# Delta rule: work of the next pair of heads placed inside the state part of the running pair

### What does this kernel compute?

```python
def chunk_gated_delta_rule(q, k, v, g, beta):
    b, s, h, dk = q.shape
    dv = v.shape[-1]
    c = GDN_CHUNK
    n = s // c

    def to_chunks(t):
        t = t.reshape((b, n, c, h) + t.shape[3:])
        return jnp.moveaxis(t, (1, 3), (0, 2))

    q = to_chunks(q * dk ** -0.5)
    k = to_chunks(k)
    v = to_chunks(v)
    beta = to_chunks(beta)
    g = jnp.cumsum(to_chunks(g), axis=-1)
    tril = jnp.tril(jnp.ones((c, c), bool))
    strict = jnp.tril(jnp.ones((c, c), bool), -1)
    gdiff = jnp.where(tril, g[..., :, None] - g[..., None, :], 0.0)
    decay = jnp.where(tril, jnp.exp(gdiff), 0.0)
    k_beta = k * beta[..., None]
    lower = jnp.where(strict, jnp.einsum('nbhcd,nbhed->nbhce', k_beta, k) * decay, 0.0)
    rhs = jnp.concatenate([v * beta[..., None], k_beta * jnp.exp(g)[..., None]], -1)
    sol = lax.linalg.triangular_solve(lower, rhs, left_side=True, lower=True, unit_diagonal=True)
    u, w = sol[..., :dv], sol[..., dv:]

    def step(state, inp):
        q_i, k_i, u_i, w_i, g_i, decay_i = inp
        v_new = u_i - jnp.einsum('bhcd,bhde->bhce', w_i, state)
        attn = jnp.einsum('bhcd,bhed->bhce', q_i, k_i) * decay_i
        o = (jnp.einsum('bhcd,bhde->bhce', q_i * jnp.exp(g_i)[..., None], state)
             + jnp.einsum('bhce,bhef->bhcf', attn, v_new))
        g_last = g_i[..., -1:]
        state = (state * jnp.exp(g_last)[..., None]
                 + jnp.einsum('bhcd,bhce->bhde', k_i * jnp.exp(g_last - g_i)[..., None], v_new))
        return state, o

    state0 = jnp.zeros((b, h, dk, dv), jnp.float32)
    _, o = lax.scan(step, state0, (q, k, u, w, g, decay))
    return jnp.moveaxis(o, (0, 2), (1, 3)).reshape(b, s, h, dv)

def gated_deltanet(h, w_in, conv_w, a_log, dt_bias, norm_g, w_out):
    b, s, _ = h.shape
    proj = h @ w_in
    qkv, z, b_logit, a_logit = jnp.split(
        proj, [2 * GDN_QK + GDN_V, 2 * GDN_QK + 2 * GDN_V, 2 * GDN_QK + 2 * GDN_V + GDN_HEADS], -1)
    qkv = jax.nn.silu(causal_depthwise_conv(qkv, conv_w))
    q, k, v = jnp.split(qkv, [GDN_QK, 2 * GDN_QK], -1)
    q = l2_normalize(q.reshape(b, s, GDN_HEADS, GDN_DK))
    k = l2_normalize(k.reshape(b, s, GDN_HEADS, GDN_DK))
    v = v.reshape(b, s, GDN_HEADS, GDN_DV).astype(jnp.float32)
    beta = jax.nn.sigmoid(b_logit.astype(jnp.float32))
    g = -jnp.exp(a_log.astype(jnp.float32)) * jax.nn.softplus(a_logit.astype(jnp.float32) + dt_bias.astype(jnp.float32))
    o = chunk_gated_delta_rule(q, k, v, g, beta)
    o = rms_norm(o, norm_g) * jax.nn.silu(z.reshape(b, s, GDN_HEADS, GDN_DV).astype(jnp.float32))
    return o.reshape(b, s, GDN_V).astype(h.dtype) @ w_out
```

### Which lines change?

The steps of `row`, `gap`, `dec`, `expRow`, `decM`, `kk`, `L0`, `L`, `knat`, `vnat` and `LT` of round i + 1 are issued within and behind the state part of round i; only round 0 has them ahead. `qk` and `decT` stay in their own round but now stand between the products of the chain. The copies `kS` and `vS` are gone: the products read `qkvT` itself. `vb` is made by ScalarE, in 4 operations a head, where VectorE made it in one. `kbg`, `kdec`, `qg`, `UO` and `attnT` move on VectorE to places between the chain's steps. The waits of ScalarE on all counters at the start of a round are gone. The banks are named by a table that rotates each round: in the state part, `v`, `s` and `o` have one bank each and the next round's first steps share the fourth and later free ones. `W2`, `wT` and `UD` have tiles of their own.

```diff
-    def __init__(self, names, heads):
-        self.names, self.heads = names.split(), heads
-        assert len(set(self.names)) == len(self.names)
+    def __init__(self, first, each, last, rounds, heads):
+
+        names = [(0, name) for name in first.split()]
+        for i in range(rounds):
+            for name in (each if i < rounds - 1 else last).split():
+                names.append((i + 1, name[:-1]) if name.endswith("+") else (i, name))
+        self.at, self.heads = {step: n for n, step in enumerate(names)}, heads
+        assert len(self.at) == len(names)
 
     def after(self, i, name, j):
-        return i * (len(self.names) * self.heads) + self.names.index(name) * self.heads + j + 2
-
-    def rounds(self, i):
-
-        return i * (len(self.names) * self.heads) + 1
+        return self.at[i, name] * self.heads + j + 2
+
+    def all(self):
+        return len(self.at) * self.heads + 1
...
     H, C = GDN_HEADS, TT
-    PE_STEPS = Steps("row kk knat vnat qk decT LT L2 U2 Y1 L4 U4 Y2 L8 Y3 YT N NT W0 N2 N2T W1 N4T W2 wT "
-                     + " ".join(f"v{n} s{n} o{n}" for n in range(C)), G)
-    ACT_STEPS = Steps("gB kS vS dec expRow decMT U L2 L4 L8 YT N N2 N4T wT " + " ".join(f"v{n} o{n}" for n in range(C)), G)
-    DVE_STEPS = Steps("gap decM qg kbg kdec vb L0 L attnT LD UD UO Y0 U2 Y1 U4 Y2 Y3 NT W0 N2T W1 W2 "
-                      + " ".join(f"s{n}" for n in range(C)), G)
+    ROUNDS = H // G
+    PE_CHAIN = "L2 U2 Y1 L4 U4 qk decT Y2 L8 Y3 YT N NT W0 N2 N2T W1 N4T W2 wT "
+    PE_STEPS = Steps("row kk knat vnat LT", PE_CHAIN + "v0 row+ s0 o0 v1 s1 o1 v2 kk+ s2 o2 v3 o3 knat+ vnat+ LT+",
+                     PE_CHAIN + "v0 s0 o0 v1 s1 o1 v2 s2 o2 v3 o3", ROUNDS, G)
+    ACT_CHAIN = "U vb L2 L4 decMT L8 YT N N2 N4T wT "
+    ACT_STEPS = Steps("gB dec expRow", ACT_CHAIN + "gB+ v0 v1 o0 dec+ expRow+ v2 o1 v3 o2 o3",
+                      ACT_CHAIN + "v0 v1 o0 v2 o1 v3 o2 o3", ROUNDS, G)
+    DVE_CHAIN = "LD UD kbg kdec Y0 U2 Y1 qg U4 UO Y2 attnT Y3 NT W0 N2T W1 W2 "
+    DVE_STEPS = Steps("gap decM L0 L", DVE_CHAIN + "s0 gap+ s1 decM+ s2 L0+ L+", DVE_CHAIN + "s0 s1 s2", ROUNDS, G)
+    PLACE = dict(row="d", kk="d", knat="a", vnat="b", LT="d", L2="c", U2="d", Y1="a", L4="b", U4="c", qk="d", decT="a", Y2="b", L8="c", Y3="d",
+                 YT="a", N="b", NT="c", W0="d", N2="a", N2T="b", W1="c", N4T="d", W2="a", wT="b")
+    PLACE_AFTER = dict(v="a", s="b", o="c")
+    banks_of = [dict(a=0, b=1, c=2, d=3)]
+    for i in range(ROUNDS):
+        was = banks_of[-1]
+        banks_of.append(dict(a=was["c"], b=was["d"], c=was["b"], d=was["a"]))
     with Stage(nc, name) as s:
-        names = ("gB kS vS gap decM qg kbg kdec vb L attnT decMT LD U UO Y0 Y1 Y2 Y3 L2 U2 expRow vnew").split()
+        names = "gB gap decM qg kbg kdec vb L attnT decMT LD U UD UO Y0 Y1 Y2 Y3 L2 U2 expRow vnew W2 wT".split()
         b = {n: [s.sb(f"{n}{j}", [P, C, P]) for j in range(G)] for n in names}
 
         for new, old in (("L4", "LD"), ("U4", "expRow"), ("L8", "gap"), ("YT", "gB"), ("N", "L"), ("NT", "decM"),
-                         ("W0", "Y0"), ("N2", "L2"), ("N2T", "U2"), ("W1", "Y1"), ("N4T", "Y2"), ("W2", "kS"), ("wT", "decMT")):
+                         ("W0", "Y0"), ("N2", "L2"), ("N2T", "U2"), ("W1", "Y1"), ("N4T", "Y2")):
             b[new] = b[old]
-        UD = [s.sb(f"UD{j}", [P, C, P]) for j in range(G)]
-        b["UD"] = UD
         state = [s.sb(f"state{j}", [P, P]) for j in range(G)]
         grow, squares = s.sb("grow", [P, P]), [s.sb(f"squares{j}", [P, P]) for j in range(G)]
         load, gained, gated = s.sem("load"), s.sem("gained"), s.sem("gated")
...
-            return bank[j][PE_STEPS.names.index(step) % len(bank[j])]
+        def ps(i, step, j):
+
+            if step in PLACE_AFTER:
+                return bank[j][banks_of[i + 1][PLACE_AFTER[step]]]
+            return bank[j][banks_of[i][PLACE[step]]]
+
+        def part(i, step, n, j):
+
+            return ps(i, step, j)[:, n, :]
+
+        def of(m):
+            return lambda j, n: b[m][j][:, n, :]
 
         with s.block() as block:
...
+                def columns(i, part):
+                    return lambda j, n: qkvT[:, i * G + j + part * H, n * P:(n + 1) * P]
+
+                def row(i):
+                    each(i, "row", of("gB"), lambda j, n: c["upper"][:], acts=["gB"])
+
+                def kk(i):
+                    each(i, "kk", columns(i, 1), columns(i, 1), acts=["expRow"], dves=["gap"])
+
+                def knat(i):
+                    turn(i, "knat", columns(i, 1))
+
+                def vnat(i):
+                    turn(i, "vnat", columns(i, 2))
+
+                def lower_turned(i):
+                    turn(i, "LT", of("L"), dves=["L"])
+
+                def system(i):
+                    if i:
...
-                        return lambda j, n: b[m][j][:, n, :]
-
-                    each("row", of("gB"), lambda j, n: c["upper"][:], acts=["gB"])
-                    each("kk", of("kS"), of("kS"), acts=["kS"])
-                    turn("knat", of("kS"))
-                    turn("vnat", of("vS"), acts=["vS"])
-                    each("qk", of("kS"), lambda j, n: qkvT[:, bass.ds(i * G + j, 1), n * P:(n + 1) * P],
-                         acts=["expRow"], dves=["gap"])
-                    turn("decT", of("decM"), dves=["L0"])
-                    turn("LT", of("L"), dves=["L", "kdec"])
-                    each("L2", of("UD"), of("LD"), dves=["UD", "vb"])
-                    each("U2", of("LD"), of("UD"), dves=["attnT"])
-                    each("Y1", of("L2"), of("Y0"), acts=["L2", "decMT"], dves=["Y0"])
...
-                            nc.tensor.matmul(ps(f"o{n}", j)[:, 0, :], b["attnT"][j][:, n, :], b["vnew"][j][:, n, :],
-                                             start=(n == 0), stop=True).then_inc(pe_done, 1)
+                            from_act(i - 1, f"o{C - 1}", j)
+                    each(i, "L2", of("UD"), of("LD"), dves=["UD"])
+                    each(i, "U2", of("LD"), of("UD"))
+                    each(i, "Y1", of("L2"), of("Y0"), acts=["L2"], dves=["Y0"])
+                    each(i, "L4", of("U2"), of("L2"), dves=["U2"])
+                    each(i, "U4", of("L2"), of("U2"))
+                    each(i, "qk", columns(i, 1), columns(i, 0))
+                    turn(i, "decT", of("decM"), dves=["Y1"])
+                    each(i, "Y2", of("L4"), of("Y1"), acts=["L4"])
+                    each(i, "L8", of("U4"), of("L4"), dves=["U4"])
+                    each(i, "Y3", of("L8"), of("Y2"), acts=["L8"], dves=["attnT"])
+                    turn(i, "YT", of("Y3"), dves=["Y3"])
+                    each(i, "N", of("YT"), of("UO"), acts=["YT"])
+                    each(i, "NT", of("UO"), of("YT"))
+                    each(i, "W0", of("NT"), of("Y3"), dves=["NT"])
+                    each(i, "N2", of("NT"), of("N"), acts=["N"])
+                    each(i, "N2T", of("N"), of("NT"))
+                    each(i, "W1", of("N2T"), of("W0"), dves=["N2T"])
+                    each(i, "N4T", of("N2"), of("N2T"), acts=["N2"])
+                    each(i, "W2", of("N4T"), of("W1"), acts=["N4T"], dves=["W1"])
+                    each(i, "wT", of("kbg"), of("W2"), dves=["W2"])
+
+                def new_values(i, n):
...
+
+                        new = part(i, "v", n, j)
+                        last = nc.tensor.matmul(new, b["W2"][j][:, n, :], b["vb"][j][:, n, :], start=True, stop=(n == 0))
+                        if n:
+                            from_act(i, "wT", j)
+                            from_dve(i, f"s{n - 1}", j)
+                            last = nc.tensor.matmul(new, b["wT"][j][:, n, :], state[j][:], start=False, stop=True)
+                        last.then_inc(pe_done, 1)
+
+                def carry(i, n):
+                    for j in range(G):
+                        from_act(i, f"v{n}", j)
+                        nc.tensor.matmul(part(i, "s", n, j), b["kdec"][j][:, n, :], b["vnew"][j][:, n, :],
+                                         start=True, stop=True).then_inc(pe_done, 1)
+
+                def outputs(i, n):
+                    for j in range(G):
+                        from_act(i, f"v{n}", j)
+                        if n:
+                            from_act(i, f"o{n - 1}", j)
+                            nc.tensor.matmul(part(i, "o", n, j), b["qg"][j][:, n, :], state[j][:], start=True, stop=False)
+                        nc.tensor.matmul(part(i, "o", n, j), b["attnT"][j][:, n, :], b["vnew"][j][:, n, :],
+                                         start=(n == 0), stop=True).then_inc(pe_done, 1)
+
+                row(0)
+                kk(0)
+                knat(0)
+                vnat(0)
+                lower_turned(0)
+                for i in range(ROUNDS):
+                    more = i + 1 < ROUNDS
+                    system(i)
+                    new_values(i, 0)
+                    if more:
+                        row(i + 1)
```

(176 more changed lines are left out.)

152 lines of the change are left out of this document (34 added, 118 removed).

### What does the profiler show before the change?

One profiled execution on the slowest core, in us unless ns is written; L12 is line 12 of the kernel. 1 busy time (PEld: TensorE's weight loads), 2 busy tenths in 40 slices (PEclk: granted clock), 3 DMA queues, 4 the chain that ended last, 5 costly groups with the idle time before them and its releaser, 6 DMA issues. The chain is left out here.

```text
span 2366.1 us, 29857 instructions; the slowest of 8 cores (2331.4 to 2366.1 us)
## 1 busy us (share of the span) xinstructions
PE 2072.5 (88%) x10899; PEld 1762.4 (74%) x10899; DVE 1546.9 (65%) x3344; ACT 815.3 (34%) x1473; POOL 592.6 (25%) x412
## 2 busy tenths in 40 slices
PE   6999688878898999999999969999999976986775
PEld 5877488878788999999999957777777764565332
DVE  3540755543589987688688548787787874436854
ACT  2223233332223564465366323333333332310000
POOL 2441100013320132133023334342233401002440
PEclk8999899989899999999999989999999997965898
DMA  4330000011424789989988999999999948047996
GB/s 126 89 89 19 2 1 1 1 53 38 116 80 139 245 289 283 287 282 297 292 280 290 294 283 314 321 312 323 321 312 326 324 146 273 6 125 274 335 334 233
DMA packets 227713, 482.35 MB, mean 204 GB/s; under 512 B 19152, under 2 KB 149680, under 8 KB 219120
## 3 DMA queue, kind: packets, MB, share of 16 engines
q1 hardware_dynamic: 129488, 235.57, 31.5%
q0 software_dynamic: 46224, 201.87, 26.1%
q10 hardware_dynamic: 51856, 43.00, 5.9%
HBM read 436.07 MB, written 44.30 MB: 203 GB/s over the span
## 5 line engine op out<-in xcount | busy, mean ns | idle before, releaser
L1921 PE MATMUL p0f_block_ps<-p0f_hTh,p0f_block_h 128*128 128x384 f32 (+1 forms) x1152 | 404.0, 351 | 28.9 <-DVE p0f_block_l L1910 11.6
L1921 PE MATMUL p0f_block_ps<-p0f_hTl,p0f_block_h 128*128 128x384 f32 (+1 forms) x1152 | 395.6, 343 | 0.0
L1921 PE MATMUL p0f_block_ps<-p0f_hTh,p0f_block_l 128*128 128x384 f32 (+1 forms) x1152 | 395.5, 343 | 0.0
L1965 POOL DMA_INDIRECT p0e_v_rows<-in_v_dram,p0h_ids x128 | 195.9, 1530 | 345.6 <-DVE trunk_h L1973 324.5
L1941 POOL DMA_INDIRECT p0f_u_rows<-in_u_dram,p0h_ids x128 | 155.1, 1212 | 502.9 <-DVE p0f_u_rows L1948 423.4
L2314 PE MATMUL p0e_ops<-p0e_vh,p0e_acth 128*128 128x512 f32 x768 | 242.1, 397 | 39.7 <-DVE p0e_actl L2344 39.4
L1921 PEld LDWEIGHTS p0f_block_ps<-p0f_hTh,p0f_block_h 128*128 128x128 f32 x1152 | 219.3, 190 | 39.9 <-issue 20.5
L2314 PE MATMUL p0e_ops<-p0e_vl,p0e_acth 128*128 128x512 f32 x768 | 238.9, 392 | 0.0
L2314 PE MATMUL p0e_ops<-p0e_vh,p0e_actl 128*128 128x512 f32 x768 | 238.3, 392 | 0.0
L1921 PEld LDWEIGHTS p0f_block_ps<-p0f_hTh,p0f_block_l 128*128 128x128 f32 x1152 | 218.6, 190 | 5.2
L1921 PEld LDWEIGHTS p0f_block_ps<-p0f_hTl,p0f_block_h 128*128 128x128 f32 x1152 | 218.9, 190 | 4.6
(11 more groups left out here) (506 smaller groups left out, 3778.8 us busy)
## 6 DMA issues: line engine op xcount, KB each, us to landing
p0f_block<-in_uT_dram SPq DMA_DIRECT2D x128, 512.0 KB
p0e_v<-in_v_dram SPq DMA_DIRECT2D x84, 512.0 KB
early<-p0f_gel ACTq DMA_DIRECT2D x128, 192.0 KB
p0h_spare<-in_v_dram SPq DMA_DIRECT2D x44, 512.0 KB
gdnp_raw<-in_a_w_in_dram SPq DMA_DIRECT2D x16, 1024.0 KB, 6.0
gates<-p0h_yard ACTq DMA_DIRECT2D x32, 512.0 KB, 8.5
p0h_spare<-gates SPq DMA_DIRECT2D x128, 128.0 KB
p0h_spare<-early SPq DMA_DIRECT2D x64, 192.0 KB
```

What stands on the lines that cost most here:

```text
L1921: last = self.nc.tensor.matmul(self.bank[r % 2][:, 0:cols], w[:, k, :], x[:, k, 0:cols], start=(k == 0 and m == 0), stop=(k == KC - 1 and ...
L1965: self.nc.gpsimd.indirect_dma_start(self.rows[i % self.RING][:], None, self.v_tab, bass.IndirectOffsetOnAxis(ap=self.ids[:, i:i + 1], axis ...
```

### How fast was the old version?

| what | value |
|---|---|
| median of 3 timed runs | 2528.36 us |
| lowest and highest of them | 2390.93 and 2530.35 us |
| time of the profiled execution | 2367.82 us |
| its span on the slowest core (all cores: 2331.4 to 2366.1 us) | 2366.1 us |
| mean granted TensorE clock of the cores | 0.932 to 0.940 |
| busy over the span: PE, DVE, ACT, POOL | 88%, 65%, 34%, 25% |

### Did it help?

The edit saved 1.4% of the run time.

| | before | changed |
|---|---|---|
| median of 5 timed runs | 2392.21 us | 2357.73 us |
| lowest and highest | 2389.96 and 2530.35 | 2352.64 and 2398.84 |
| time of the profiled execution | 2367.82 us | 2357.73 us |
| span of its slowest core | 2366.1 us | 2356.0 us |
| stage of the delta rule, mean of 8 cores | 254.7 us | 225.6 us |

The ratio is 0.9855, 95% interval 0.983 to 0.988: 28.7 to 40.7 us less. Two of the three runs behind the first table's median of 2528.36 us fell in a slower state of the chip, which the ratio leaves out; over five runs the median is 2392.21. The stage is taken on each core from its first `gB` copy to ScalarE's first table load of the next stage (260.25 to 514.22 on core 0 before, 263.16 to 489.34 on core 1 changed).

The account below looks back on a forecast made before the run. VectorE was taken to pace each round's first part, PE the chain. Later rounds win 8.4 us each, 25 over three, round one 2: about 27 us off 2528, so 2501 us, range 2345 to 2512.

Parts of the forecast that it names:

- the time of 2501 us: Whole kernel: about 27 us, or 1.1%, taken off 2528 us, all of it in the delta rule.
- within 2%: Whole kernel: time changed by no more than 2% either way, chance 0.86.
- The forecast per later round: Delta rule, three later rounds: 16.50 us vanish, 9.6 come back, the clock returns 1 to 2; 8.4 us won a round.
- The first part of a round vanishes as a part of its own: Three later rounds, ahead of the chain: the 16.50 us in which VectorE sets the pace vanish as a separate part.
- `qk` and `decT` add 2.7 us to the chain: Chain of products on PE: the two moved steps lengthen it by 2.7 us.
- The clock gives back 1 to 2 us: PE in later rounds: hardly resting before the chain, it gets a higher granted clock, worth 1 to 2 us a round.
- `row` and `kk` cost 2.6 us in the state part: State part on PE: the two products add 3.6 us, of which an estimated 1 us fills PE's waits.
- `knat`, `vnat`, `LT` and the gap to `L2` cost 4.3 us: Behind the state part: the three steps take 2.6 us, and from LT over U to UD a gap of 1.7.
- Round one wins 2 us: Round one: qg, kbg, kdec, vb leave the way to the chain, slow decM stays, qk and decT added; 2 us won.
- The way to the other side: State part: VectorE's gap, ScalarE's exponentials and single banks cost 3 us in each of 12 chunks; kernel 9 us slower, 2537 us.

### Why was the prediction right in its sum and wrong in its time?

**The cause of the gain.** The change made the stage of the delta rule 29 us shorter (254.7 to 225.6 us, mean of the cores), and profiled on one chip with the kernel before, the whole execution went from 2387.19 to 2358.05 us. A later round went from 61.74 to 53.27 us, since TensorE no longer waits ahead of its chain of products for decays and a lower system that are made one after the other: they are made during the state part of the round before. Two halves make it. With only the new order of steps (`qk`, `decT`, `attnT`, `qg`, `kbg`, `kdec` and `UO` between the steps of the chain, `vb` on ScalarE, no copies of k and v) and the next round's first steps behind the state part, the stage took 245.0 us: 9.7 us gained. With only the overlap, the other steps where they were, it took 240.5 us: 14.2 gained. Together they give 29.1, about 5 more than the sum. The way from the last `o` product to `L2` was 17.52 us before, 13.45 with the order alone, 9.08 with the overlap alone, and 4.06 with both: 4.07 and 8.44 us less apart, 13.46 together, so 0.95 us a round of the extra gain lie there. Another 0.8 a round lie in the state part, where each half alone pays the same wait for the one PSUM bank of `o`, and both together pay it once. Over three rounds that is about 5 us. The overlap is the larger half: 14.2 us by itself, and 19.4 on top of the new order.

**The step that failed: the time of 2501 us.** The prediction took 27 us off the measured median of 2528.36 us. Two of the three runs behind that median took 2528 and 2530 us and the third 2390.93; over five runs three lie from 2389.96 to 2392.21, their median is 2392.21 us, and the changed kernel's is 2357.73. So the forecast time lay above that of the kernel before, though a gain was forecast. The range from 2345 to 2512 us held the measured time only because it reached from one level of the runs to the other, and was several times as wide as the change. The profiled execution of 2367.82 us with its span of 2366.1 stood beside the median and agreed with the lowest run within 1%; the saving had to be taken off there or off the lowest run of 2390.93, for 2341 to 2364 us.

**The forecast gain.** Forecast were 27 us, 1.1%. Measured were 34.5 us (28.7 to 40.7) in the first timing, 29.4 of 2376.72 in a second, and 29 in the stage; "within 2%" was right. The forecast per later round was 8.4 us, and the measured one 61.74 - 53.27 = 8.47. Its terms:

- The first part of a round vanishes as a part of its own, 16.50 us: right as to the mechanism, too low as to the size. The 16.50 us were counted from the `gB` copy; from the start of the last `o` product to that copy lay 1.02 us more, which the prediction had left in the state part and which the change removes as well. From product to product the piece went from 17.52 to 4.06 us.
- `qk` and `decT` add 2.7 us to the chain: right. From the start of `qk` to the step behind `decT` it is 346.17 - 343.51 = 2.66 us.
- The clock gives back 1 to 2 us: right in the later rounds, 1.7. The start of `L2` lay 3.57 us ahead of that of `U2` before and 1.86 with the change. Before, PE waited ahead of `L2` and went through only 16 instructions in the chain's first 3.50 us at a granted clock of 0.50, which is 1.2 GHz, the lower of its two levels (1.2 and 2.4). The change went through 31 there, at 1.00. The Trainium skill (TensorE: Matmul & The Clock Gate, What's actually happening) has it that the default state is the throttled one and that activity releases it; by that rule, the trace agrees.
- `row` and `kk` cost 2.6 us in the state part (3.6 of products, of which 1 would fill waits): too low, and this is the term of the gain that was furthest off. The state part grew from 9.98 to 14.03 us, by 4.05. With the new order alone it is 10.77 us with nothing put into it: 0.8 us are there without the two products, since the last `o` products wait 0.87 us until ScalarE has emptied the single bank of `o`. On ScalarE that copy stands behind the `vnew` copy of the last chunk; whether the bank or this order is to blame was not taken apart. The sum put this wait at nothing, though the prediction named the single banks as a way to lose. The two products add the other 3.26 us, so they filled 0.3 us of waits and not 1; `row` itself waits 0.74 us for the `gB` copy.
- `knat`, `vnat`, `LT` and the gap to `L2` cost 4.3 us: a little too high, 4.06. PE waits 1.06 us for `UD`.
- Round one wins 2 us: too low. In the mean of the cores, from the first `gB` copy to the first `v`, it went from 57.45 to 52.63 us, by 4.8. The way to `L2` became 8.2 us shorter and the chain 3.4 longer, of which `qk` and `decT` are 2.7. The rest is the clock, which in round one went the other way. Before, the chain of round one began at full clock on 5 of the 8 cores, and with the change on 2. On the slowest core of each trace, before and then changed:

```profile
284.48:287.98 3.50, 3.50 (x31) 3.50 (x32) 3.47 (x6) 1.17 (x2) 0.00 (x0) 1.00 0.00 0
279.12:282.62 3.50, 3.50 (x16) 3.50 (x17) 3.50 (x6) 2.59 (x9) 0.00 (x0) 0.50 0.00 0
```

In the mean of the cores the three later rounds give 25.1 us of the 29.1, round one gives 4.8, and the last state part costs the 0.8 of the `o` bank.

The sum was right partly by luck. In a later round the state part cost 1.45 us more than forecast, and the 1.02 us ahead of the `gB` copy, which the prediction had not counted as won, made up for most of that; the gap and the clock gave the rest.

**The way to the other side.** It was feared that `gap` and the two exponentials stand ahead of the steps that carry the state, 3 us a chunk. The whole state part grew by 4 us in 4 chunks, 1 us each, and most of that is the two products themselves. `gap` (2.15 us on VectorE) does stand between `s0` and `s1`, but PE had `v1`, `s1` and `o1` to do meanwhile, and VectorE then waited another 0.59 us for `o1`.

**What lies behind the stage.** In the first pair of traces two stages of the first expert layer, `p0f` and `p0e`, which stream their tables from HBM, took 1335 us with the change and 1316 before, as if most of the gain were given back. Profiled on one chip they took 1330 with it and 1333 before. The gain stays.

### What carries over to other kernels?

When a serial part that waits on its own results and a part bound by VectorE alternate, put the next round's work into the serial part, and in the same step clear VectorE's list ahead of the first product: either alone left PE waiting ahead of the chain (3.40 us with the overlap alone, 1.13 + 2.50 + 1.06 us with the order alone). A prediction starts from the level that the profiled execution and the lowest run show, not from the median of three runs that lie 140 us apart. A stage that streams from HBM is compared only between traces of one chip: its level moved by 17 us with the kernel unaltered, over half of what this change is worth.

### What did the hardware show besides?

**The same wait, three clocks.** With the overlap alone, PE waited 3.40 us ahead of `L2` in each of three rounds, after the same steps, and the chain's first 3.50 us had a granted clock of 0.50, 1.00 and 0.61; the rounds took 58.2, 55.6 and 57.3 us. Their chains took 35.09, 32.52 and 34.15 us, so up to 2.6 us of a round come and go with the clock where the program and the wait are the same. With a wait of 1.06 us, as in the change, all three later chains went through 31 instructions in their first 3.50 us, on each of the 8 cores and in each of three traces, where the kernel before, with waits of 1.6 to 1.9 us and others ahead of them, went through 16 to 20 in the same chains.

**VectorE beside GpSimd.** In round one GpSimd multiplies `z` by the norm's weights (`grow`) while VectorE makes the decays and the lower system. Changed kernel, round one, VectorE and then GpSimd:

```profile
265.02 2.16 DVE L818 TENSOR_SCALAR gdnr_gap<-gdnr_bank,gdn_sum 128x128 f32<-128x128 f32 x8 [3.01 <-PE gdnr_bank L609]
267.10 4.64 DVE L825 TENSOR_TENSOR gdnr_decM<-gdnr_gap,trunk_lower 128x512 f32<-128x512 f32 x2
271.66 2.15 DVE L830 SCALAR_TENSOR_TENSOR gdnr_L<-gdnr_bank,gdn_beta,gdnr_decM 128x128 f32<-128x128 f32 x8
273.73 3.53 DVE L836 TENSOR_TENSOR gdnr_L<-gdnr_L,trunk_strict 128x512 f32<-128x512 f32 x2
277.18 1.28 DVE L857 TENSOR_TENSOR gdnr_LD<-gdnr_L,trunk_block 128x512 f32<-128x512 f32 x2
```

```profile
266.09 10.62 POOL L580 TENSOR_TENSOR gdn_z<-gdn_z,gdnr_grow 128x1024 f32<-128x1024 f32 x4 [63.76 <-DMA gdnr_grow<-in_a_norm_g_dram]
```

The two steps whose inputs both lie in SBUF took 4.64 and 3.53 us where the next rounds have 1.29 and 1.45, and the step between them, which reads PSUM, kept its 2.15 us; after GpSimd's last instruction, at 276.7, `LD` took 1.28 again. That is some 5 us of round one, and both kernels pay it, the one before on `decM` and `qg`. The Trainium skill (SBUF — State Buffer, Who interferes with whom) describes a port pair shared by VectorE and GpSimd as an exclusive lock, and says that a VectorE instruction with two SBUF inputs contends for it with a GpSimd instruction that reads SBUF; by that rule, the trace agrees. That moving GpSimd's work away would win those 5 us wasn't tried.
